# Small operations of a Strassen-like projection moved beside its block products

**Profile.** How to read it: one execution, slowest core, us unless ns; L and a number is a source line. 1 busy time by engine, 2 the same in 40 slices (tenths; PEclk the granted TensorE clock), 3 DMA queues, 4 the chain that set the end, 5 groups by cost and what they waited for, 6 DMA issues and landing times. The chain is left out here.

```text
span 2536.8 us, 40445 instructions
## 1 busy us (share of the span) xinstructions
PE 2267.1 (89%) x12961; PEld 1929.5 (76%) x12962; DVE 1519.9 (60%) x2005; ACT 1184.3 (47%) x1977; POOL 772.5 (30%) x605
## 2 busy tenths in 40 slices
PE   2699589989859998998998995898999999999995
PEld 2587478677747787886777884788999999999992
DVE  7656565663444337885753456787766385656645
ACT  3342122243213324574423222787776385666655
POOL 2444246455535542100006542211222122121210
PEclk8799799999979998999999996899999999999998
DMA  6254366466447426436957433999999599787987
GB/s 232 83 183 133 136 212 215 152 231 221 160 165 254 176 83 240 143 111 219 311 186 232 151 132 133 317 349 352 305 316 291 154 317 290 241 269 232 288 283 282
DMA packets 358470, 556.59 MB, mean 219 GB/s; under 512 B 49373, under 2 KB 264949, under 8 KB 353912
## 3 DMA queue, kind: packets, MB, share of 16 engines
q1 hardware_dynamic: 327722, 458.66, 53.3%
q0 software_dynamic: 18000, 65.54, 10.0%
q10 hardware_dynamic: 12672, 31.46, 3.2%
HBM read 416.96 MB, written 138.63 MB: 219 GB/s over the span
## 5 line engine op out<-in xcount | busy, mean ns | idle before, releaser
L573 PE MATMUL proj_psum<-proj_v,proj_l_hi 128*128 128x512 f32 x1064 | 432.3, 406 | 118.2 <-POOL proj_l_lo L529 36.6
L2204 PE MATMUL moe_p_gu<-moe_hi_gu,moe_xT_hi 128*128 128x256 f32 x1504 | 427.1, 284 | 1.3 <-DVE moe_xT_lo L2366 1.3
L576 PE MATMUL proj_psum<-proj_v,proj_l_lo 128*128 128x512 f32 x1064 | 426.6, 401 | 0.0
L575 PE MATMUL proj_psum<-proj_v,proj_l_hi 128*128 128x512 f32 x1064 | 426.1, 400 | 0.0
L2206 PE MATMUL moe_p_gu<-moe_hi_gu,moe_xT_lo 128*128 128x256 f32 x1504 | 423.0, 281 | 0.0
L2205 PE MATMUL moe_p_gu<-moe_lo_gu,moe_xT_hi 128*128 128x256 f32 x1504 | 422.9, 281 | 0.0
L573 PEld LDWEIGHTS proj_psum<-proj_v,proj_l_hi 128*128 128x128 f32 x1064 | 205.9, 193 | 175.0 <-issue 64.3
L2114 DVE TENSOR_TENSOR moe_lo_gu<-raw_gu,moe_hi_gu 128x1024 fp32r<-128x1024 f32 x256 | 302.9, 1223 | 45.6 <-ACT moe_hi_gu L2108 45.6
L2204 PEld LDWEIGHTS moe_p_gu<-moe_hi_gu,moe_xT_hi 128*128 128x128 f32 x1504 | 284.9, 189 | 3.6 <-issue 1.7
L2205 PEld LDWEIGHTS moe_p_gu<-moe_lo_gu,moe_xT_hi 128*128 128x128 f32 x1504 | 285.0, 190 | 2.1
L2206 PEld LDWEIGHTS moe_p_gu<-moe_hi_gu,moe_xT_lo 128*128 128x128 f32 x1504 | 284.8, 189 | 0.0
(11 more groups left out here) (347 smaller groups left out, 4262.0 us busy)
## 6 DMA issues: line engine op xcount, KB each, us to landing
raw_gu<-in_w_exp_gate SPq DMA_DIRECT2D x256, 256.0 KB, 6.5
raw_gu<-in_w_exp_up SPq DMA_DIRECT2D x256, 256.0 KB, 7.2
raw_d<-in_w_exp_down SPq DMA_DIRECT2D x128, 512.0 KB, 10.1
proj_raw<-in_w_in SPq DMA_DIRECT2D x38, 1024.0 KB, 6.5
projected<-proj_out SPq DMA_DIRECT2D x76, 512.0 KB, 3.6
proj_w_rest<-in_w_ada SPq DMA_DIRECT2D x8, 2048.0 KB, 10.4
y_sum<-proj_w_rest SPq DMA_DIRECT2D x20, 512.0 KB, 7.7
proj_ada<-in_w_ada SPq DMA_DIRECT2D x8, 1024.0 KB, 8.2
```

The source lines that it names most:

```text
L573: pe.matmul(bank, l_hi[:, slot, k, :], v_hi(i)[:, k, :], start=(k == 0 and not again), stop=False, skip_group_check=again)
L575: pe.matmul(bank, l_hi[:, slot, k, :], v_lo(i)[:, k, :], start=False, stop=False, skip_group_check=again)
L576: mm = pe.matmul(bank, l_lo[:, slot, k, :], v_hi(i)[:, k, :], start=False, stop=(k == HK - 1), skip_group_check=again)
L2204: pe.matmul(bank, x_hi, w_hi, start=first, stop=False)
```

**Timings so far.**

| | us |
|---|---|
| median of 3 runs | 2535.66 (2532.45 to 2542.1) |
| profiled execution | 2538.53 |
| its span | 2536.8 |
| busy: PE, DVE, ACT, POOL | 2267.1, 1519.9, 1184.3, 772.5 |
| mean granted TensorE clock | 0.951 of 2.4 GHz |

**Reference program.**

```python
mod = silu(c) @ w_ada + b_ada                      # six rows of 1024: shift, scale, gate, twice
h = rmsnorm(x, g_pre_mix) * (1 + sc_m) + sh_m
proj = h @ w_in                                    # 1024 x 4864: pooling | q | k | v | two gates
u = proj[:, :512]                                  # four groups of 128 channels, windows 2, 4, 8, 16
pooled = (cs - cs_lagged_by_w) / min(t + 1, w) - u # cs: running sum over tokens
```

**Change tried.**

- Pairs go in natural order, so the pooling pairs are groups 0, 1, 19 and 20, and their tiles are stored as they are. `window_mean` works in groups 22 to 29: a unit (one tile, one half) is loaded back from `projected`, scanned in two parts, and stored.
- `make_t` runs in the middle and at the end of group 6, and in the middle of groups 7 and 8, instead of at the end of group 5 and in the middle of groups 6, 7 and 8.
- Token tiles 4 to 7 are loaded, squared and scaled ahead of the last two chunks. The low parts of R21, R22 and T1 are VectorE's, in another order.
- The row sums are 32 matmuls with a column of `acc` sums each; biases and gains are loaded as rows and transposed; the finished 32 columns are transposed back.
- ScalarE's copies of stage blocks 4 to 6 go behind the next group's left blocks; stage blocks 0 to 3 are loaded right behind the row sums; the modulation row is stored a group later.
- The stores of the cut weights are issued by SP.

```diff
-    TURNED_FIRST, T_FIRST, ADA_FIRST, ROW_GROUP, CUT_FIRST, ZERO_FIRST, QK_GROUP = 1, 5, 9, 17, 20, 21, 29
-    ORDER = (2, 3, 4, 5, 6, 7, 0, 1) + tuple(range(8, PAIRS))
+    TURNED_FIRST, T_FIRST, ADA_FIRST, ROW_GROUP, CUT_FIRST, ZERO_FIRST, POOL_FIRST, QK_GROUP = 1, 6, 9, 17, 20, 21, 22, 32
     def pair_at(g):
-        return ORDER[g % PAIRS]
+        return g % PAIRS
+    def pool_unit(g):
+        n = g - POOL_FIRST
+        return (n // 2, 1 - n % 2) if 0 <= n < 2 * POOL_TILES else None
+    def t_pieces(g):
+        return ((0,), (1,)) if g == T_FIRST else ((2,), ()) if g == T_FIRST + 1 else ((3,), ()) if g == T_FIRST + 2 else ((), ())
...
+                def store_cut(n):
+                    sp.wait_ge(cut_lo_ready, n + 1)
+                    for part in range(2):
+                        sp.dma_start(later_cut(n, part), cut[:, part, :]).then_inc(cut_stored, 16)
+                def load_u(g):
+                    n, half = pool_unit(g)
+                    at = 16 if half == 0 else 0
+                    sp.dma_start(scan[0][:, at:wide], proj[ds(n * P, P), ds(half * HALF - 16 + at, wide - at)]).then_inc(u_loaded, 16)
+                def store_u(g):
+                    n, half = pool_unit(g)
+                    sp.wait_ge(u_made, g - POOL_FIRST + 1)
+                    sp.dma_start(proj[ds(n * P, P), ds(half * HALF, HALF)], scan[result_of(n)][:, 16:wide]).then_inc(u_stored, 16)
...
+                    if k == KD - 3:
+                        for t in range(4, KD):
+                            load_x(t)
...
                     if g:
                         store(g - 1)
+                    for n in later_of(g - 1)[1:]:
+                        store_cut(n)
...
+                    if pool_unit(g - 1):
+                        store_u(g - 1)
+                    if pool_unit(g):
+                        load_u(g)
...
                     if g == ROW_GROUP:
-                        sp.wait_ge(row_added, 8)
+                        sp.wait_ge(rest_summed, 1)
+                        for i in range(4):
+                            load_stage(i)
+                    if g == ROW_GROUP + 1:
+                        sp.wait_ge(final_ready, 1)
+                        sp.dma_start(mod_dram.rearrange("o (r p) -> (o r) p", p=P), mod_rows).then_inc(mod_stored, 16)
                     if g == PAIRS - 1:
                         for i in range(4, NP):
                             load_stage(i)
                     for n in later_of(g):
                         load_later(n)
+                    for n in later_of(g)[:1]:
+                        store_cut(n)
...
                     nc.scalar.activation(cut[:, 0, :].bitcast(F32R), later_raw(n), ACT.Copy).then_inc(cut_hi_ready, 1)
-                    act.wait_ge(cut_lo_ready, n + 1)
-                    for part in range(2):
-                        act.dma_start(later_cut(n, part), cut[:, part, :]).then_inc(cut_stored, 16)
...
                     left_high(g + 1, 0)
-                    if last:
-                        stage_high(4)
                     left_high(g + 1, 1)
-                    if last:
-                        stage_high(5)
                     turned_odd(g, 3)
                     left_high(g + 1, 2)
                     left_high(g + 1, 3)
                     if last:
+                        stage_high(4)
+                        stage_high(5)
                         stage_high(6)
...
-                right_low(R21)
-                left_low(0, 4)
-                right_low(R22)
-                right_low(T1)
...
-                for n in range(8):
-                    if n >= 3:
-                        pe.wait_ge(row_added, n - 2)
-                    pe.matmul(psum[0:1, SPARE + n % 3, :], ones[:, :], acc[:, ds(n * 512, 512)], start=True, stop=True
-                              ).then_inc(row_summed, 1)
+                for n in range(4 * KD):
+                    mm = pe.matmul(rest_sums[:, n:n + 1], acc[:, ds(n * P, P)], ones[:, :], start=True, stop=True)
+                mm.then_inc(rest_summed, 1)
+                group(ROW_GROUP)
+                pe.wait_ge(mod_ready, 4)
+                pe.transpose(final_rows, mod_final[:, :], ident[:, :]).then_inc(final_turned, 1)
...
+                def window_mean(g, later):
+                    n, half = pool_unit(g)
+                    window, done = POOL_WINDOWS[n], g - POOL_FIRST
+                    steps_of = window.bit_length() - 1
+                    for step in range(steps_of):
+                        if (step >= 2) != later:
+                            continue
+                        if step == 0:
+                            dve.wait_ge(u_loaded, 16 * (done + 1))
...
-                for k in range(KD - 2, KD):
-                    add_chunk(k)
+                add_chunk(KD - 2)
+                for t in range(4, KD):
+                    reciprocal(t)
+                    scale_x(t)
+                add_chunk(KD - 1)
...
                     left_sums(g + 1)
-                    if g and is_pool(g - 1):
-                        window_mean(g - 1, 0)
-                        dve.sem_inc(tile_ready, 1)
-                    if 0 <= g - 1 - T_FIRST < 3:
-                        make_t(g - T_FIRST)
+                    if pool_unit(g):
+                        window_mean(g, False)
+                    for kk in t_pieces(g)[0]:
+                        make_t(kk)
...
-                    if is_pool(g):
-                        window_mean(g, 1)
-                    if g == T_FIRST:
-                        make_t(0)
+                    if pool_unit(g):
+                        window_mean(g, True)
+                    for kk in t_pieces(g)[1]:
+                        make_t(kk)
```

More of the change, by code:

```diff
@@ L104, in project @@
     MOD_BANK, SPARE = 7, 5
-    assert IN_TILES // 2 - FIRST_GATE == KD and sorted(ORDER) == list(range(PAIRS))
+    assert IN_TILES // 2 - FIRST_GATE == KD
     def pair_at(g):
-        return ORDER[g % PAIRS]
+        return g % PAIRS
     def half_of(g):
@@ L304, in _ @@
                 load_raw(0)
-                for t in range(4, KD):
-                    load_x(t)
                 load_raw(1)
@@ L457, in _ @@
                 act.wait_ge(eps_ready, 1)
-                for t in range(4):
+                for t in range(KD):
                     mean_square(t)
@@ L471, in _ @@
                 right_high(R21, early_block[R21])
-                for t in range(4, KD):
-                    mean_square(t)
                 take_t(0)
@@ L479, in _ @@
                 act.wait_ge(by_act, 8)
-                right_high(R22, early_block[R22])
                 act.wait_ge(blocks_ready, 3)
@@ L484, in _ @@
                 right_high(T3, early_block[T3])
-                right_high(T1, early_block[T1])
                 act.wait_ge(blocks_ready, 4)
                 right_high(T4, early_block[T4])
+                right_high(T1, early_block[T1])
+                right_high(R22, early_block[R22])
                 for g in range(GROUPS):
@@ new lines, in window_mean @@
+                def window_mean(g, later):
[7 more added lines that the diff above has]
+                            dve.wait_ge(u_loaded, 16 * (done + 1))
+                            if done:
+                                dve.wait_ge(u_stored, 16 * done)
+                            if half == 0:
+                                chain.link(dve.memset(scan[0][:, 0:16], 0.0))
+                        reach = 1 << step
+                        src, dst = scan[0] if step == 0 else scan[2 - step % 2], scan[1 + step % 2]
+                        at = 2 * reach - 1
+                        chain.link(tt(dst[:, at:wide], src[:, at:wide], src[:, at - reach:wide - reach], ALU.add))
+                    if later == (steps_of > 2):
+                        total, raw_u, made = (t[:, 16:wide] for t in (scan[2 - steps_of % 2], scan[0], scan[result_of(n)]))
+                        head = 0
+                        if half == 0:
+                            head = window - 1
+                            chain.link(tt(total[:, :head], total[:, :head], inv[:, :head], ALU.mult))
+                            tt(made[:, :head], total[:, :head], raw_u[:, :head], ALU.subtract)
+                        chain.link(dve.scalar_tensor_tensor(out=made[:, head:], in0=total[:, head:], scalar=1.0 / window,
+                                                            in1=raw_u[:, head:], op0=ALU.mult, op1=ALU.subtract))
+                        dve.sem_inc(u_made, 1)
@@ L817, in _ @@
                 right_low(R11, early_block[R11], 0)
-                for t in range(4, KD):
-                    reciprocal(t)
-                    scale_x(t)
+                right_low(R21, early_block[R21], 0)
                 for step in (8, 10, 12, 14):
@@ L835, in _ @@
                 right_low(T4, early_block[T4], 0)
+                right_low(T1, early_block[T1], 0)
+                right_low(R22, early_block[R22], 0)
                 for g in range(GROUPS):
```

131 lines of the change are left out of this document (55 added, 76 removed).

**Effect.** Faster: a run takes 3.2% less time than it did.

The changed kernel takes 2454.24 us (median of 4 runs, 2453.77 to 2465.1) beside 2537.64 for the kernel before (4 runs, 2532.45 to 2542.1). The ratio is 0.9682, 95% interval 0.9649 to 0.9716: faster by 3.2%. The forecast was 2441, range 2413 to 2474. The profiled execution took 2454.68 us, its span is 2453.0.

A forecast was written before the change was run, and what follows sets the result against it. The projection was taken as bound by TensorE, held up by POOL, VectorE and ScalarE. Terms -6 - 42 - 4 - 5 - 38 = -95 from 2538.5 gave 2443.5, at the median 2440.7, said as 2441; range 2413 to 2474.

The forecast's parts named there:

- case A: Whole kernel: the terms come as summed, 2441 us, own range 2425 to 2458; chance 0.64.
- the modulation row: Sums behind group 16: 32 one-column matmuls take 3.94 us instead of 8.69, the wait stays; -4 us, bounds -5 and -2.
- Start, -6: Start and group 0: first product 6.2 us later, yet group 0 ends 6.3 us earlier; taken as -6, bounds 0 and -9.
- the wait of 4.17 us for scaled tiles goes: Group 0: loading token tiles 4 to 7 ahead of chunks 6 and 7 removes TensorE's 4.17 us wait.
- Groups 7 to 9, -42: Groups 7 to 9: pool units leave, removing 47.4 us of loss except 5 us; -42, bounds -47 and -36.
- Group 19, -5: Group 19: the 8.29 us wait goes, but `take_t` is late behind stage copies; -5 us, from +2 to -9.
- Groups 20 to 34, -38: Groups 20 to 34: stores on SP and moved scan remove 57 us, 19 stay; -38, bounds -55 and -15.
- The units of windows 2 and 4: Groups 22 to 29: these four pool units cost nothing, as their first two steps stand where groups 10 to 15 lose nothing.
- Rival C: Pool-unit groups stall through POOL and SP: 28 us for steps, 15 for loads; 2467, or 2465 at the median; chance 0.14.
- The rule weighed against this part: Groups 20 to 34: scan steps meeting POOL wait up to one POOL operation, about 1 us; 28 us if none hidden.

The follow-up runs named there:

- the second run: The changed kernel, unaltered, run once more on the chip of the other follow-ups: 2462.27 us.
- the tiles-late run: Against the changed kernel, token tiles 4 to 7, with their mean squares and scalings, go back behind the last two modulation chunks: 2443.32 us.
- the rows mended: Against the changed kernel, the rows to cut for group g + 1 are loaded in group g: 2443.94 us, groups 23 to 30 171.9 us.

**Why the prediction was right, and the step that was wrong.**

*The size and the sign were right, by the likeliest case A.* 2454 lies 13 us above its 2441, inside A's own range. Four of five terms came within some 3 us.

*The failed step is the modulation row:* "32 matmuls with a column each, 3.94 us. -4.7." The duration was taken from the row with "x32" in the earlier trace rows as if it were 32 matmuls. It is 16 matmuls of the code in two passes each, as the "x16" of the row above it is 8, which the same paragraph did count as passes. 32 matmuls are 64 passes: 7.4 us at 2.4 GHz, and in one row 11.24 at the clock they got. With the half clock after it and 1.97 us for the bias rows the term is +4.8 in the profile; the second run of the same kernel has +2.5, without that last wait. The wait ahead of the row, which was to stay at 3.68 us, was 1.12; that made the miss 2.6 us smaller and was not foreseen. The bounds, -5 and -2, held no dearer matmul, and none of the rivals had one: it explains 6.5 (the second run) to 9 of the 13 us.

*Start, -6:* the sum was right, in part by luck, and its parts were not. The step "the wait of 4.17 us for scaled tiles goes" gave the early tiles a gain that came from elsewhere; alone they cost 9.3 us, as the tiles-late run shows. Chunk 7 was added by 44.6, as forecast (44.3). The first product's delay was put at 6.2 us and was 9.0 (52.2 to 61.2): the column sums at the half clock, 6.96 us against 3.94, are the difference. From its first product on, group 0 got shorter by 14.6 us where the working has 12.5, so that the two misses nearly cancel.

*Groups 7 to 9, -42:* right, with the 5 us left in group 7 for the reason given (6.5 measured, none with the pieces a group earlier). That the rest is the scan's leaving is read from the profile, where the waits of 17.0 and 12.1 us for `take_u2` in groups 8 and 9 are gone; no kernel put the scan back.

*Group 19, -5:* the wait was foreseen on ScalarE in front of product 2, and there it is, 5.48 us; it came to -2. Inside the bounds. What the place of `take_t` costs was only half of it: VectorE's low part stood next in line.

*Groups 20 to 34, -38:* -36.8. The stores were shown as a cause by putting them back (+17 to +21); the scan's old place is what is left by subtraction. Of the 19 us that were to stay, 14 were for steps of the scan ahead of `take_u2` and 5 for loads. The total came near (groups 20 to 34 lose 20.6 us over undisturbed ones), the waits do not look like that sum: 12.9 us at the first left block and 0.7 for `take_u2` in groups 23 to 30 (11.3 and 5.3 in the second run). The scan's late steps are there, but mostly hidden under the rows that SP sends late; with the rows mended they are worth 13.1 us, near the 14. The units of windows 2 and 4, which were to cost nothing, leave the 2.2 us of group 26. Rival C named this chain through SP; it has the right mechanism and too large a price, 15 us for loads on top of the steps where the two lie side by side.

*The rule weighed against this part* is that of the Trainium skill, SBUF — State Buffer, "Who interferes with whom", by which the later of a VectorE operation with two SBUF inputs and a GpSimd operation that reads SBUF waits for the other. The trace agrees that some steps are slower beside POOL: 2.13 us at 655.64 in the changed kernel against 1.24 alone. The 28 us that the rule would give with nothing hidden are not there. Seven of the 28 steps and last operations take 1.85 to 2.21 us and the others 1.2 to 1.3, some 6 us in all; six of the eight short operations on the first few columns take 1.14 to 1.23 us instead of 0.16, another 6. With rows and late steps both moved, TensorE loses 158.8 - 153.8 = 5.0 us in groups 23 to 30 for every reason together.

**What to carry to other kernels.**

Count the passes in a row before taking its duration as a price: the count behind an "x" is of the instructions in the trace, and the code has to say how many one call becomes. Two chains that end at the same engine hide each other, so an edit that gives nothing alone, or even loses, may be half of the gain; try the two together before dropping either. When work moves to another queue, read what stands behind it there, and when several edits share one place, undo them one by one: the net -5.6 us at the start was -14.9 and +9.3.

**What the hardware showed that was not expected.**

A matmul with one column is dear: a pass of it takes 0.115 us at 2.4 GHz (16 in 1.84 us) where a pass with 512 columns takes 0.229 (19.23/84). In the stretch of such passes the weight loads are busy all the time (2.59 of 2.60 us). The granted clock fell to 1.2 GHz in a row of 64 such passes with no idle time between them, with and without a wait ahead of the row, and stayed at 1.00 when the same passes came in lots of 16 between products of 512 columns.

Evictions from PSUM have two prices by their tile: VectorE's take 0.68 us and ScalarE's 0.60 in most groups, mostly 1.08 and 1.10 in groups 3, 4, 6, 7, 9 and 10 and again in 22, 23, 25, 26, 28 and 29. Those are the pairs of tiles with dilation 4 and 16, whose columns are written with a stride. In the kernel before, whose order of pairs is another, the same pairs have the longer evictions (groups 1, 2, 4, 5, 9 and 10 of the first half), so that the price goes with the tile and not with what runs beside it. Six of the eight groups that got a pool unit are among them, with six VectorE evictions of 0.4 us more in each; the longest wait that the rows and late steps leave, 2.2 us, stands in such a group, 26. Whether the stride alone makes the price was not tried. The Trainium skill, SBUF — State Buffer, "Door 1: The DMA port swizzle", says that SBUF is reached in lines of 16 bytes and that each access that goes to a new line pays for it; 0.68 us for neighbouring columns and 1.08 for strided ones agree with that.
